# Issuing half of a layout change's DMA transfers from ScalarE's queue instead of SyncE's

## The edit

The 16 transfers of the second half (chunks 2 and 3 of `y_ph`) leave SP. ACT issues them, in `y_back`, between the last SiLU and value chunk 2, after it has waited for its own last SiLU. The transfers, their semaphore and who waits for it are as before. SP goes on after the first half to the next weights.

```diff
@@ sp_program
                 if kind == "O" and u == 1:

                     y4v = y4.rearrange("p (j q) n -> p j q n", j=4)
-                    for half in range(2):
-                        sp.wait_ge(s_y4, m * NG + 8 * half + 8)
-                        for q in range(4):
-                            for p in range(NP):
-                                sp.dma_start(out=y_ph[32 * q:32 * q + 32, 2 * half:2 * half + 2, p * Q:(p + 1) * Q],
-                                             in_=y4v[32 * p:32 * p + 32, 2 * half:2 * half + 2, q, :]).then_inc(s_yl[half], 16)
+                    sp.wait_ge(s_y4, m * NG + 8)
+                    for q in range(4):
+                        for p in range(NP):
+                            sp.dma_start(out=y_ph[32 * q:32 * q + 32, 0:2, p * Q:(p + 1) * Q],
+                                         in_=y4v[32 * p:32 * p + 32, 0:2, q, :]).then_inc(s_yl[0], 16)
@@ act_program, mixer
+                def y_back():
+
+                    y4v = y4.rearrange("p (j q) n -> p j q n", j=4)
+                    act.wait_ge(s_y4, m * NG + 16)
+                    for q in range(4):
+                        for p in range(NP):
+                            act.dma_start(out=y_ph[32 * q:32 * q + 32, 2:4, p * Q:(p + 1) * Q],
+                                          in_=y4v[32 * p:32 * p + 32, 2:4, q, :]).then_inc(s_yl[1], 16)
+
@@
                 v_chunk(1)
                 ln_silu(2)
                 ln_silu(3)
+                y_back()
                 v_chunk(2)
                 v_chunk(3)
```

## What the kernel has to compute

```python
def token_mixer(h, w_in, b_in, conv_a_w, conv_a_b, ln_a_g, ln_a_b, conv_b_w, w_out):
    u = jnp.einsum("bsd,de->bse", h, w_in) + b_in.astype(h.dtype)
    a_val, a_gate, g_b, g_c, v_sc = jnp.split(
        u, [D_CONF, 2 * D_CONF, 2 * D_CONF + D_SC, 2 * D_CONF + 2 * D_SC], axis=-1)
    a = a_val * jax.nn.sigmoid(a_gate)
    a = causal_dwconv(a, conv_a_w) + conv_a_b.astype(a.dtype)      # 31 taps
    a = jax.nn.silu(layernorm(a, ln_a_g, ln_a_b))                  # over 512 channels
    s = g_b * causal_dwconv(g_c * v_sc, conv_b_w)                  # 3 taps
    y = jnp.concatenate([a, s], axis=-1)
    return jnp.einsum("bse,ed->bsd", y, w_out)

for l in range(DEPTH):                                             # DEPTH = 2
    x = x + token_mixer(rmsnorm(x, mix_norm_g[l]), ...)
    x = x + conv_ffn(rmsnorm(x, ffn_norm_g[l]), ...)
out = rmsnorm(x, final_norm_g)
```

## The kernel as it stood

| | |
|---|---|
| median of 3 runs | 3440.21 us (3438.27 to 3440.76) |
| profiled execution | 3434.72 us, span of its slowest core (core 5) 3433.7 us |
| PE busy | 2987.8 us (87%), 13952 matmuls |
| DVE busy | 1774.0 us (52%) |
| ACT busy | 1088.7 us (32%), 1847 instructions |
| POOL busy | 589.5 us (17%) |
| chain that ended last, by engine | PE 71%, DMA 8%, SPq 6%, DVE 6%, ACT 3%, issue 2%, POOL 2% |
| in that chain: transfers of y issued on SP, L428 | 4% |
| the y transfers | 256 of 32 KB, 1.9 us from issue to landing |
| mean granted TensorE clock | 0.943 (slowest core), 0.943 to 0.947 over all cores |

### One profiled run, no edit

How to read it: one execution, slowest core, us unless ns; L and a number is a source line. 1 busy time by engine, 2 the same in 40 slices (tenths; PEclk the granted TensorE clock), 3 DMA queues, 4 the chain that set the end, 5 groups by cost and what they waited for, 6 DMA issues and landing times.

```text
span 3433.7 us, 38583 instructions; the slowest of 8 cores (3404.3 to 3433.7 us)
## 1 busy us (share of the span) xinstructions
PE 2987.8 (87%) x13952; PEld 1382.6 (40%) x13952; DVE 1774.0 (52%) x1506; ACT 1088.7 (32%) x1847; POOL 589.5 (17%) x374
## 2 busy tenths in 40 slices
PE   2467686999898889999996878999998888999996
PEld 0133332444344344444432434444443434444442
DVE  4124344747625345746833354673763443674772
ACT  1022223505313233505412322540531322450531
POOL 1401012303300111302401101230320101230330
PEclk9778898999999999999997989999999999999998
DMA  9768539826813242212424313222221414221231
GB/s 204 193 119 134 119 84 138 158 76 147 153 62 115 70 126 68 86 62 74 155 85 154 103 53 118 74 86 68 71 82 59 126 53 131 72 87 63 74 133 58
DMA packets 114696, 351.29 MB, mean 102 GB/s; under 512 B 15056, under 2 KB 48080, under 8 KB 112848
## 3 DMA queue, kind: packets, MB, share of 16 engines
q1 hardware_dynamic: 102704, 264.15, 24.7%
q0 software_dynamic: 11808, 84.68, 14.2%
HBM read 354.28 MB, written 76.28 MB: 125 GB/s over the span
## 4 chain that ended last, share of the span: by engine, by line
PE 71%; DMA 8%; SPq 6%; DVE 6%; ACT 3%; issue 2%; POOL 2%; another core or an unknown queue 1%; ACTq 0%; DVEq 0%; POOLq 0%
PE ps L597 34%; PE ps L615 17%; PE ps L499 7%; PE ps L575 7%; SPq L428 4%; PE ps L525 4%; DMA ring<-sCA 2%; DVE stg L837 2%; SPq L419 2%; PE ps L450 1%; DMA sCA<-hbuf 1%; DMA sCA<-x 1%; DMA stg<-stg 1%; DMA ring<-sD 1%; DMA ring<-sU 1%
## 5 line engine op out<-in xcount | busy, mean ns | idle before, releaser
L597 PE MATMUL ps<-hbuf,ring 128*128 128x512 bf16 x5632 | 1233.8, 380 | 26.5 <-DMA ring<-sU 26.5
L597 PEld LDWEIGHTS ps<-hbuf,ring 128*128 128x128 bf16 x5632 | 552.4, 98 | 696.6 <-issue 36.6
L743 ACT ACTIVATE stg<-ps,prm_sb 128x1022 f32<-128x1022 f32 x352 | 391.4, 1112 | 1056.9 <-PE ps L597 1056.9
L499 PE MATMUL ps<-hbuf,ring 128*128 128x512 bf16 x2560 | 614.8, 400 | 122.4 <-DVE stg L837 59.0
L615 PE MATMUL ps<-stg,ring 128*128 128x512 bf16 x2816 | 624.2, 384 | 27.3 <-POOL stg L1126 18.8
L1126 POOL TENSOR_TENSOR stg<-stg 128x1022 bf16<-128x1022 f32 x176 | 414.6, 2356 | 1304.6 <-ACT stg L751 1283.7
L931 DVE SCALAR_TENSOR_TENSOR stg<-ps,prm_sb,stg 128x1022 f32<-128x1022 f32 x352 | 450.5, 1280 | 336.7 <-ACT edge L747 336.2
L934 DVE SCALAR_TENSOR_TENSOR stg<-ps,prm_sb,stg 128x1022 f32<-128x1022 f32 x352 | 451.1, 1281 | 37.8 <-DVE stg L931 1.4
L499 PEld LDWEIGHTS ps<-hbuf,ring 128*128 128x128 bf16 x2560 | 257.1, 102 | 474.6 <-issue 211.5
L615 PEld LDWEIGHTS ps<-stg,ring 128*128 128x128 bf16 x2816 | 278.5, 99 | 370.4 <-issue 47.6
L647 ACT ACTIVATE sqb<-x 128x1024 bf16<-128x1024 f32 x160 | 165.7, 1056 | 582.9 <-DVE x L968 250.7
(11 more groups left out here) (71 smaller groups left out, 1215.9 us busy)
## 6 DMA issues: line engine op xcount, KB each, us to landing
ring<-sU SPq DMA_DIRECT2D x176, 512.0 KB, 3.3
ring<-sD SPq DMA_DIRECT2D x64, 704.0 KB, 4.3
ring<-sA SPq DMA_DIRECT2D x80, 512.0 KB, 4.2
ring<-sCA SPq DMA_DIRECT2D x64, 576.0 KB, 5.0
sU<-wU POOLq DMA_DIRECT2D x22, 1024.0 KB, 14.1
ring<-sO SPq DMA_DIRECT2D x32, 512.0 KB, 3.4
x<-xT POOLq DMA_DIRECT2D x24, 512.0 KB, 13.4
outT<-x POOLq DMA_DIRECT2D x24, 512.0 KB, 4.4
```

The source lines that it names most:

```text
L499: ins = pe.matmul(single(n, h), lhsT=W[:, c, s * 128:(s + 1) * 128], rhs=hb[:, c, h * H:(h + 1) * H], start=c == 0, stop=c == NCH - 1)
L597: ins = pe.matmul(single(n0 + q, h), lhsT=W[:, c, s * 128:(s + 1) * 128], rhs=hb[:, c, h * H:(h + 1) * H], start=c == 0, stop=c == NCH - 1)
L743: act.activation(out=acc[j % 2][s][:, 2:], in_=double(n0 + q)[:, 2:], func=AF.Identity, scale=pcol(l * PL + P_CFW + q * 3 + 2)).then_inc(s ...
```

## Timing with the edit

New time over old: 1.0132, so slower.

| | before | after |
|---|---|---|
| median, us | 3439.73 (3438.27 to 3440.76) | 3491.59 (3479.71 to 3703.23) |
| ratio of the times | | 1.0132, 95% interval 1.0091 to 1.0173 |
| mean span of the 8 cores in the profiled execution, us | 3420.1 | 3460.6 |
| last SiLU to the last output-projection matmul, sum over the 8 mixers, mean of 8 cores, us | 394.1 | 435.4 |

The change makes the kernel slower by 1.3%. The last row of the table is worked out from the traces of all cores: for every mixer the time from the end of its last SiLU activation to the end of its last output-projection matmul, 47 to 53 us before and 53 to 58 us after.

What follows compares the result with a forecast made beforehand. It took TensorE's wait at each mixer's end as the bound, now set by ACT's delayed value chunk: 4.3 + 1.0, about 5.2 us for each of 8 mixers, 42 us, giving 3482 us, range 3450 to 3512 us.

Steps and rivals of the forecast that it cites:

- Issues on ACT as long as on SP: In each mixer after the last SiLU, an issue holds ACT's sequencer as long as SP's, 0.64 us, from 1265.9 to 1276.1 us.
- a short issue on ACT: An issue on ACT takes 0.1 us instead of 0.64; transfers land near 1270 us, time about 3375 us; faster had chance 0.11.
- The gain from the transfers: At each mixer's end, the last transfer of y lands only 1 to 2 us earlier than before.
- The chain of the delay: ACT's value chunk, some 10.2 us later, delays VectorE's product, 16 input-projection matmuls, ACT's last chunk, conv B; output projection starts about 1289 us.
- two restarts that cancel: TensorE restarts at the low clock in the last input-projection block, no longer in the output projection; about 3.4 us each.
- both restarts at the low clock: TensorE restarts cold in both the last input-projection block and the output projection: 8.5 us per mixer, 68 us.
- the new one free: TensorE's new wait before the last input-projection block costs no clock: 2 us per mixer, 15 us.
- The sum: Per mixer 4.3 us later output projection plus 1.0 us for its three lost early matmuls, about 5.2 us; 8 mixers, 42 us.
- faster case: With 0.1 us issues on ACT, TensorE's wait before the output projection and its cold restart vanish, 8 us per mixer; about 3375 us.

## Afterwards

### Why the prediction was right

**The main cause.** ACT issued the 16 transfers in the order of its instructions and did nothing else meanwhile. That took it 10.1 to 10.7 us in every mixer, ahead of a value chunk (on ACT) on which VectorE's product, the last 16 input-projection matmuls, ACT's last value chunk, conv B and the output projection hang one after another. The stretch from the last SiLU to the end of the output projection grew by 5.2 us for each of 8 mixers, 41.3 us, and the mean span of the cores by 40.5 us. Holding ACT for 10.2 us with idle activations, with every transfer left on SP, lengthened the same stretch by 37.9 us and the kernel by a factor of 1.009. Issuing the same 16 transfers on ACT one value chunk later made the kernel faster than before (0.994).

**Issues on ACT as long as on SP.** The prediction took 0.64 us for each, from SP's 32 in 20.46 us. Right: 16 took 10.12 us on ACT in the mixer read, 0.63 us each, and 10.3 us in the median. The case in which it would have ended faster, a short issue on ACT, did not come.

**The gain from the transfers: 1 to 2 us earlier, and worth nothing.** Slightly low, and without effect: GpSimd's last copy ended 16.4 us behind the last SiLU instead of 18.7, while the output projection could not start before 25.4 us.

**The chain of the delay.** Right step by step. Predicted was an output projection that starts 23 us behind the last SiLU, with the restart of TensorE at the low clock priced apart. 25.4 us was measured, and 2.0 of them are that restart, which leaves 23.4.

**The clock: two restarts that cancel.** The prediction let the new idle time of TensorE cost a restart at the low clock, 3.4 us, and let the one of the output projection, 3.4 us, go away. That they cancel was right, and the size was not. In the row that it read, the clock was 0.50 for 3.4 us, in which 8 matmuls ran; at the full clock 8 take 1.7 us (128 take 27.91), so this stretch lost 1.7 us and not 3.4. Measured as means over all mixers and cores, the last 16 input-projection matmuls took 5.6 us for 3.6, a loss of 2.0 us, and the output projection gave back 1.9 us. In the mixer read the second was larger: its last 125 matmuls took 30.03 us before, and all 128 take 27.91 us after, 2.8 us less for the same 125. The size drops out of the forecast, but not out of its two other cases (both restarts at the low clock, 68 us; the new one free, 15 us), which it set too far apart.

**The sum.** By these means each mixer lost 4.4 us by the later start, 0.65 us by the three early matmuls that it no longer has, and 2.0 us by the new restart, less the 1.9 us of the old one. That makes 5.2 us and 41.3 us in all. The prediction had 4.3 + 1.0, with the restarts cancelling, and 42 us. That the one mixer that was read would stand for all was partly luck: on its own core it lost 5.3 us, but the single mixers of the 8 cores lost between 2.5 and 7.4 us.

**What the wait was worth.** The prediction priced the vanished wait and its restart at the low clock at 8 us per mixer, for its faster case. Without the second half's transfers the kernel took 66 us less, 8.2 us per mixer, ratio 0.982. Of these 7.4 us lie in the stretch from the last SiLU to the end of the output projection.

**Where the loss begins.** The old wait hid part of the delay. With 8 issues on ACT, a hold of 5.3 us, nothing was lost that can be measured (0.9997, interval 0.9980 to 1.0014). A hold of 6.2 us by idle activations cost between nothing and little (1.0017, interval 0.9975 to 1.0060), and one of 10.2 us cost 1%. Worked out from the stretches: an output projection at the full clock takes 27.9 us in six of the eight mixers, and the stretch before was 48.8 us in such a mixer, so the output projection could start up to 20.9 us behind the SiLU for free. It started there with 8 issues on ACT (20.8 us), and at 25.4 us, 4.5 us too late, with all 16.

**Contention of the two queues** is there, but far too small to be the cause. While ACT issued, an issue of a y transfer on SP took 0.60 us (median; 0.59 otherwise), and one weight load per mixer took 0.48 us to issue for 0.32. SP's first 16 took 10.19 us in the median before and after. From issue to landing a y transfer took 1.9 us in the median on either queue; on ACT's the mean was 2.2 us, and 2.5 us with the issues one value chunk later, the run that was faster than before. The Trainium skill, page "DMA: Bandwidth & Descriptors", section "Issuing engines are not separate DMA queues", says that issuing on several engines saves only the time that the sequencer needs to initiate the transfer, "which is usually small relative to the DMA itself". The first part agrees with the traces here: SP was free of 16 issues, some 10 us, and a transfer landed no sooner. The second does not hold for these transfers: 0.60 us of issue against 1.9 us from issue to landing, and 16 of them one behind another make 10 us, five times the 1.9 us of one transfer.

### What to carry to other kernels

Moving DMA issues to another engine moves their time too, and that time stands in no busy share: look in the timeline for what the engine does next, and follow what waits for it. ACT was idle two thirds of the span, yet the 10 us fell ahead of its most urgent instruction; one instruction later the old wait hid the delay. A wait that the change removes hides about as much new delay as it and the slow restart behind it had cost, here 8 us, so halving a harmful move can make it free without making it useful.

### What the runs showed of the hardware

- ACT's issues begin while its last activation still runs: with the issues behind value chunk 2 the first began at 1255.13 us, the chunk ran from 1254.96 to 1256.05 us. The same 0.17 us from the chunk's start to the first issue stands in all 8 mixers on all 8 cores. So this issue, whose semaphore was ready, didn't wait for the arithmetic ahead of it.
- Two queues that issue at the same time slow each other little: 0.60 us for the issue of a y transfer on SP while ACT was issuing, 0.59 us otherwise. The issue of a 512 KB weight load, shorter, suffered more: 0.48 us for 0.32, in all 64 cases. On ACT the issue of a y transfer took 0.62 us.
- An Identity activation of 128x256 f32 from SBUF took 0.31 us in a row of them, a SiLU of the same size with bf16 output 0.52 us (4 in 2.08 us), both back to back. The two differ in their operands too (the SiLU reads its scale and bias from SBUF), so the runs don't show which of these makes the difference.
